# A pooling and state-space layer on eight cores: the scan of four quads cut in three parts, the readout put at its quad's end, and loads and waits put elsewhere

## Chip, cores and metric

The kernel runs on the eight cores of one Trainium2 chip. Each core has its own engines: TensorE (PE in the profile), VectorE (DVE), ScalarE (ACT), GpSimd (POOL) and SyncE (SP, which here only issues DMAs). The metric is the device time of the slowest core, in microseconds (us). Each core owns 128 of the 1024 latent tokens. The cores don't talk: each computes what it needs of all 1280 tokens (256 of context and 1024 latent) itself.

## What is computed

The reference is one layer, cut here to what matters:

```
shift, scale, gate = split(silu(c) @ ada_w + ada_b, 3)          # and the same for the context's c_ctx
h = rmsnorm(x, norm_g) * (1 + scale) + shift                    # 1024 x 2048; hc for the 256 context tokens
proj = h @ in_w                                                 # u_pool | u_ssm | z
pool_out = per group g: (box_mean_w(u_pool) - u_pool) @ pool_w[g], times pool_scale    # w = 2, 4, 8, 16
hs_f, hs_b = complex diagonal scan over all tokens, both ways, started from the context's last state
y = gelu(Re(C h) of both ways + d_skip * u_ssm)
ssm_out = y1 * sigmoid(y2), with y1 | y2 = y @ glu_w + glu_b
x = rmsnorm(x + gate * ((pool_out | ssm_out) * silu(z)) @ out_w, final_g)
```

The state-space part has 64 groups of 16 channels, each with 64 complex states per direction.

## The kernel before

The order of the work on each engine is written out by hand; engines meet only at semaphores, and an engine runs its own list strictly in order. A wait therefore holds all that stands behind it on that engine, DMA issues included.

**Start.** SP loads the tokens as 16 columns of 1280 (eight loads of 1.28 MB, tile y), and then the modulation weights in 64 loads of 0.5 MB (ada_buf, a ring of four; a load waits until the chunk four before it is used). ACT squares each column, PE sums the squares (L487), VectorE makes the inverse norm, PE spreads it over the partitions (spread_rms, L495), ACT evicts it (L812). The modulation is done in four blocks b of 16 chunks; PE multiplies a chunk (L550), ACT and VectorE copy the result rows (L838, L1255), PE turns them into columns (L565), and VectorE makes scale and shift of four columns of y from them. spread_rms stands behind the twelfth chunk of block 0. Between the chunks of blocks 1 to 3, PE does the first twelve of the 16 steps k of pass 0.

**Projection of the state-space inputs.** Three passes p of 16 steps k. Float32 precision is had by three matmuls on two halves of each operand (L501 to L503). For each step ACT makes the high half of the column (L830, L831) and VectorE the low half (L1247, L1248); for every second step they split a chunk of weights (L819, L1240). At a pass's end ACT evicts the sums (L854, tile ust), and SP stores them to memory (u_scr, eight issues an eviction). An eviction waits for the store of the one before it in its buffer. In pass 1, after each step, PE multiplies two of the 32 chunks of the gate's weights (gate_chunk, L529; gate_w, a ring of four that SP fills between its weight loads), and VectorE adds the sum to the bias at the start of pass 2 (L1350). During passes 1 and 2 VectorE and POOL make the pooling windows' means, in pads that POOL sets to zero at the end of pass 0 (L1537). VectorE waits for that ahead of its first split of pass 1. The differences (pdif) are stored to memory (pd_scr) and come back later as dif, four groups of 1 MB.

**Scan stage.** The 64 groups go as NQ = 16 quads of four groups, and four quads form a batch. For each quad q:
- POOL makes a table ET (table), two quads ahead; PE turns it (turn_e, L670), ACT evicts it (E).
- PE makes the states of all slots (states, L680), in the same banks into which it turns the next quad's table. VectorE multiplies them with weights (slots, L1408, L1409; s_read follows), ACT copies the own slot's states (own_states, L952), and only then may PE turn the next table.
- PE makes the taps of the quad's convolution (strips, L705, L709), ACT evicts them (strip, two buffers; L922), and SP lays them out as eight slices a quad (lay_taps, L440) into Mt, four buffers. ACT may overwrite a strip only when its taps are laid.
- VectorE makes the readout tables F for the next quad (L1395 to L1397).

Once a batch, VectorE makes the states that come into the own slot, then the recurrence over it (scan, L1433 to L1448), then the states at its sub-chunks (scanned, L1454 to L1465). ACT lays them out (lay_h, L997, L998), and PE reads them out together with the taps (readout, L728 and L731), whereupon ACT applies the GELU (L988) and PE turns the result (turn_y, L743). In this kernel scan(b) follows the products of quad 4b + 3, scanned(b) those of quad 4b + 4, and the readout stands in quad 4b + 5 between the states and the next turn.

Between these PE does "units" of the z and pooling projections (L609, L619), whose weights SP loads in two halves, three units ahead, into w3 (L406, L410). FILL_BEFORE and STRIP_AT say how many units stand in a quad ahead of the turn and behind the taps. In the trace most quads have one and one; quads 2, 5, 8, 11 and 13 have none ahead of the turn, and quad 12 has two. The pooling units begin with the last unit of quad 9. Loads of dif for the third and fourth pooling group wait until the units before are used (L420).

**Tail.** The readout of the last batch, the GLU, the output projection (24 MB of weights) and the final norm.

The planner's lines that place the units:

```
share = np.cumsum([0] + [(1.2, 0.9, 0.9, 1)[q % QB] if q >= QB else 1 for q in range(NQ - 1)] + [0])
FILL_BEFORE = [min(FILL - 1, int(np.searchsorted(upto, upto[-1] * x / share[-1]))) for x in share]
STRIP_AT = [max(FILL_BEFORE[q], FILL_BEFORE[q + 1] - 1) for q in range(NQ)]
```

## Time and profile before

| | |
|---|---|
| median of three runs | 759.97 us (759.38 to 762.1) |
| the profiled execution | 760.22 us |
| its span, slowest core (core 6) | 758.4 us; the others 745.0 to 755.1 |
| busy: PE, DVE, ACT, POOL | 616.8, 479.8, 245.3, 263.1 us |
| mean granted clock of TensorE, core 6 | 0.913 |
| first column load issued by SP | 2.13 us, behind three small ones |
| pass 0 complete, pass 1, pass 2 | 216, 307, 402 us |
| first states of quads 0, 4, 8, 12 | 407.9, 464.3, 527.3, 595.0 us |
| scan of the last batch ends | 654.2 us |

The profile is of the slowest core, and its times count from the first instruction. The device time holds 1.8 us more than the span. In a row of the timeline the number behind the start is the time that the instruction, or the group of equal instructions, took, and the brackets hold how long its engine had been idle before it and what released it. A granted clock of 1.00 is TensorE's upper level of 2.4 GHz, 0.50 its lower of 1.2 GHz.

### The profile page before, as it was taken

What the parts mean: (1) busy time and instruction counts of PE and PEld (TensorE: products, weight loads), DVE (VectorE), ACT (ScalarE), POOL (GpSimd) and SP (SyncE); (2) the same over time, 40 slices, a digit from 0 to 9 for tenths busy, and PEclk for the clock granted to TensorE, in tenths of its full rate; (3) what the DMA queues carried; (4) which work ended last, traced back from release to release, by engine and by line L of the source; (5) the groups of instructions that cost most, each with busy time, mean ns of one, the idle gap of its engine ahead of it and who ended that gap; (6) DMA issues with size and microseconds to landing.
All of it is one profiled execution on the core that took longest, in us unless ns stands there. A gap on an engine that the chain in (4) does not pass through costs nothing.

```text
span 758.4 us, 12625 instructions; the slowest of 8 cores (745.0 to 758.4 us)
## 1 busy us (share of the span) xinstructions
PE 616.8 (81%) x5008; PEld 401.8 (53%) x5008; DVE 479.8 (63%) x745; ACT 245.3 (32%) x506; POOL 263.1 (35%) x343
## 2 busy tenths in 40 slices
PE   1566798989779999898995987697577987799994
PEld 0010454545656676687784554554466876344441
DVE  6430848791628898799947469978974976600104
ACT  2630403030424444343224342453342354210101
POOL 1000000000013505449298998399399270000000
PEclk9995699999889999999997899799798899899998
DMA  8979797974187989531355667278549543999961
GB/s 245 331 235 288 247 266 244 274 235 141 28 219 184 286 235 290 119 105 43 102 175 138 177 191 207 87 217 222 159 109 287 152 182 80 267 303 317 333 227 55
DMA packets 98292, 151.77 MB, mean 200 GB/s; under 512 B 10805, under 2 KB 74293, under 8 KB 96313
## 3 DMA queue, kind: packets, MB, share of 16 engines
q1 hardware_dynamic: 85114, 136.03, 60.3%
q0 software_dynamic: 1728, 8.39, 3.4%
q10 hardware_dynamic: 11392, 6.56, 3.1%
q8 instruction: 39, 0.64, 0.3%
q14 instruction: 19, 0.16, 0.1%
HBM read 136.26 MB, written 10.49 MB: 193 GB/s over the span
## 4 chain that ended last, share of the span: by engine, by line
PE 53%; DVE 18%; DMA 15%; POOL 4%; SPq 3%; ACT 3%; issue 2%; ACTq 1%; DVEq 0%; POOLq 0%
PE ps L501 7%; PE ps L502 6%; PE ps L503 6%; PE ps L609 6%; DMA y<-in_xT 4%; PE ps L658 4%; PE ps L647 4%; PE ps L550 4%; PE ps L619 4%; DMA ada_buf<-in_ada_mod 4%; PE ps L680 3%; DMA gate_w<-in_ada_gate 3%; PE ps L705 2%; PE ps L792 2%; DVE h_lo L1248 2%
## 5 line engine op out<-in xcount | busy, mean ns | idle before, releaser
L501 PE MATMUL ps<-h_hi,w_hi 128*128 128x512 f32 (+1 forms) x384 | 148.8, 387 | 26.5 <-DVE h_lo L1248 23.6
L502 PE MATMUL ps<-h_lo,w_hi 128*128 128x512 f32 (+1 forms) x384 | 141.7, 369 | 0.0
L503 PE MATMUL ps<-h_hi,w_lo 128*128 128x512 f32 (+1 forms) x384 | 140.7, 366 | 0.0
L501 PEld LDWEIGHTS ps<-h_hi,w_hi 128*128 128x128 f32 x384 | 75.7, 197 | 64.0 <-issue 31.3
L503 PEld LDWEIGHTS ps<-h_hi,w_lo 128*128 128x128 f32 x384 | 75.7, 197 | 11.9
L502 PEld LDWEIGHTS ps<-h_lo,w_hi 128*128 128x128 f32 x384 | 76.1, 198 | 9.9
L1248 DVE SCALAR_TENSOR_TENSOR h_lo<-y,mod,h_hi 128x1024 fp32r<-128x1024 f32 x48 | 70.6, 1471 | 0.0
L609 PE MATMUL ps<-w,h_own 128*128 128x512 f32 x128 | 62.3, 631 | 7.4 <-ACT ust L854 4.4
L1532 POOL DMA_DIRECT2D w_raw<-in_w_ssm x8 | 4.5, 558 | 169.7 <-PE ps L503 169.5
L550 PE MATMUL ps<-ada_buf,cs 128*2 128x256 f32 x512 | 45.9, 456 | 11.7 <-DMA ada_buf<-in_ada_mod 11.0
L831 ACT ACTIVATE h_hi<-y,mod 128x1024 fp32r<-128x1024 f32 x48 | 54.6, 1138 | 0.0
L1408 DVE TENSOR_TENSOR TV<-ps,WT 128x1152 f32<-128x1152 f32 x16 | 21.7, 1357 | 48.8 <-PE ps L680 48.3
L658 PE MATMUL ps<-w,brT 128*128 128x512 f32 x96 | 45.2, 628 | 4.7 <-ACT brT L1010 4.7
L670 PE MATMUL ps<-ident,ET 128*128 128x128 f32 x128 | 21.1, 320 | 34.0 <-ACT Sown L952 31.2
L830 ACT ACTIVATE h_hi<-y,mod 128x256 fp32r<-128x256 f32 x48 | 24.2, 505 | 67.9 <-DVE y L1269 34.5
L487 PE MATMUL ps<-sq,ones 128*32 128x320 f32 x128 | 19.5, 740 | 30.0 <-ACT sq L805 30.0
L1416 DVE TENSOR_REDUCE sred<-TV 128x72 f32<-128x1152 f32 x32 | 41.8, 1348 | 2.3
L1240 DVE TENSOR_TENSOR w_lo<-w_raw,w_hi 128x768 fp32r<-128x768 f32 x24 | 25.5, 1063 | 27.8 <-POOLq L1539 15.9
L1570 POOL TENSOR_TENSOR ET<-TG 128x512 f32<-128x512 f32 x32 | 42.1, 1315 | 2.5
L609 PEld LDWEIGHTS ps<-w,h_own 128*128 128x128 f32 x128 | 24.6, 202 | 33.2 <-issue 32.9
L680 PEld LDWEIGHTS ps<-X,E 128*128 128x128 f32 x256 | 38.3, 198 | 6.4 <-issue 6.1
L819 ACT ACTIVATE w_hi<-w_raw 128x768 fp32r<-128x768 f32 x24 | 20.3, 846 | 63.3 <-PE ps L503 39.3
(249 smaller groups left out, 1062.0 us busy)
## 6 DMA issues: line engine op xcount, KB each, us to landing
ada_buf<-in_ada_mod SPq DMA_DIRECT2D x64, 512.0 KB, 6.0
gate_w<-in_ada_gate SPq DMA_DIRECT2D x32, 512.0 KB, 7.5
w<-in_w_z SPq DMA_DIRECT2D x32, 512.0 KB, 6.7
w<-in_out_w SPq DMA_DIRECT2D x32, 512.0 KB, 15.1
y<-in_xT SPq DMA_DIRECT2D x8, 1280.0 KB, 19.9
w<-in_w_pool SPq DMA_DIRECT2D x16, 512.0 KB, 7.1
w<-in_glu_w SPq DMA_DIRECT2D x16, 512.0 KB, 16.5
w_raw<-in_w_ssm SPq DMA_DIRECT2D x48, 128.0 KB, 4.4
```

The source lines that it names most:

```text
L501: pe.matmul(dst, wh, ah, start=start, stop=False, skip_group_check=True)
L502: pe.matmul(dst, wh, al, start=False, stop=False, skip_group_check=True)
L503: return pe.matmul(dst, wl, ah, start=False, stop=stop, skip_group_check=True)
L550: mm = pe.matmul(ps[32 * q:32 * q + 2, 7, ADA], cs[:, k, :], ada_buf[n % 4][:, q, :], start=k == 0, stop=k == KT - 1)
L609: mm = pe.matmul(ps[:, 7, :], h_own[:, k, :], w[:, NB * kk:NB * (kk + 1)], start=k == 0, stop=k == KT - 1)
L619: mm = pe.matmul(ps[:, 6 + pool_group(i) // 2, PGW * (i % 2):PGW * (i % 2 + 1)], dif[i % 2][:, k, :], w[:, PGW * kk:PGW * (kk + 1)], start ...
L658: mm = pe.matmul(ps[:, n, :], brT[:, i, :], w[:, NB * n:NB * (n + 1)], start=i == 0, stop=False)
L680: mm = pe.matmul(ps[:, g, NC * ri:NC * (ri + 1)], E[:, q % 2, g, ri, :], X[:, s, g, OC * ri:OC * ri + NC], start=True, stop=True)
L831: act.activation(h_hi[s][:, TC:], y[:, k, TC:], ACT.Identity, bias=mod[:, 1, k, 0:1]).then_inc(sm("h_hi_ready"), 1)
L1248: STT(h_lo[s][:, TC:], y[:, k, TC:], mod[:, 1, k, 0:1], hi[:, TC:], ALU.add, ALU.subtract).then_inc(sm("h_ready"), 1)
L1416: e = dve.tensor_reduce(sred[:, i, :, :].rearrange("p g s -> p (g s)"), t.rearrange("p g s c -> p (g s) c"), AX.X, ALU.add)
L1570: link(TT(ET[s][:, ri, :, :, :], t0, t1, op))
```

## The change

- **Start.** ACT now issues the ten small loads. SP issues the column loads at once and puts two modulation weight loads behind each column load but the first. PE does chunks 0 to 13 of block 0 between the sums of squares, chunks 14 and 15 after them, and then spread_rms.
- **Gate.** The first four gate chunks are multiplied after block 3, ahead of steps 12 to 15 of pass 0; SP issues the gate loads 0 to 7 ahead of the weights of pass 1. The last two steps of pass 1 have no chunk.
- **Pads.** VectorE waits for the zeroed pads only ahead of its first write into them.
- **Differences.** The first two groups of dif are loaded ahead of the quads, not ahead of unit 15 (at present in quad 6).
- **Scan.** The incoming states are made after the products of quad 4b + 3 (incoming, into Z), the scan after those of quad 4b + 4, and scanned after those of quad 4b + 5. ACT puts the own states of quad 4b + 4 into a new tile Snew, and copies them into Sown in the next quad.
- **Readout.** It stands at the end of quad 4b + 5, behind taps and units; lay_h and gelu follow it on ACT. SP lays the taps of quads 4b + 4 and 4b + 5 together, behind the unit loads of quad 4b + 5. POOL's turns of the scan's rotation move a quad later.

The order of VectorE's work and of POOL's and all counts of bytes are otherwise as before. The changed lines:

```diff
...
+        Snew = q4("Snew", [128, GQ, 2, OC])
...
+        GATE_FIRST = 4
...
-            for t, src in ((P["lre"], "lam_re"), (P["lim"], "lam_im"), (P["ldt"], "log_dt")):
-                sp.dma_start(t[:, :], a[src]).then_inc(sm("lam_loaded"), 16)
+            def ada_load(n):
+                if n >= 4:
+                    sp.wait_ge(sm("ada_used"), n - 3)
+                sp.dma_start(ada_buf[n % 4][:, :, :], a["ada_mod"][n // KT, n % KT]).then_inc(sm(f"ada_loaded{n % 4}"), 16)
-                if k2 == 0:
-                    sp.dma_start(c_in[:, :, :], a["c_cols"]).then_inc(sm("c_loaded"), 16)
-                    for t, src in ((adab[:, :, :], "adab_cols"), (ng[:, :], "ng_cols"), (rmask[:, :], "row_mask"),
-                                   (omask[:, :], "chunk_mask"), (csel[:, :, :], "ctx_sel"), (dT[:, :], "d_rep")):
-                        sp.dma_start(t, a[src]).then_inc(sm("small_loaded"), 16)
-            for b in range(4):
-                for k in range(KT):
-                    n = KT * b + k
-                    if n >= 4:
-                        sp.wait_ge(sm("ada_used"), n - 3)
-                    sp.dma_start(ada_buf[n % 4][:, :, :], a["ada_mod"][b, k]).then_inc(sm(f"ada_loaded{n % 4}"), 16)
+                if k2 > 0:
+                    ada_load(2 * k2 - 2)
+                    ada_load(2 * k2 - 1)
+            for n in range(14, 4 * KT):
+                ada_load(n)
...
+            for n in range(GATE_FIRST + 4):
+                gate_load(n)
-            for n in range(4):
-                gate_load(n)
...
-                for n in range(2 * k + 4, 2 * k + 6):
+                for n in range(2 * k + GATE_FIRST + 4, 2 * k + GATE_FIRST + 6):
...
-                if u == POOL0 - 2:
-                    sp.wait_ge(sm("pd_stored"), 16 * KT // 4)
-                    sp.wait_ge(sm("h_used"), STEPS)
-                    for g in range(2):
-                        sp.dma_start(dif[g][:, :, :], pd_scr[:, :, pool_group(g), :]).then_inc(sm(f"dif_loaded{g}"), 16)
...
+            sp.wait_ge(sm("pd_stored"), 16 * KT // 4)
+            sp.wait_ge(sm("h_used"), STEPS)
+            for g in range(2):
+                sp.dma_start(dif[g][:, :, :], pd_scr[:, :, pool_group(g), :]).then_inc(sm(f"dif_loaded{g}"), 16)
-                if q < NQ - 1:
+                late = q >= QB and q % QB in (0, 1)
+                if q < NQ - 1 and not late:
+                if late and q % QB == 1:
+                    lay_taps(q - 1)
+                    lay_taps(q)
...
+            def modulate(b, k):
+                n = KT * b + k
+                pe.wait_ge(sm(f"ada_loaded{n % 4}"), 16 * (n // 4 + 1))
+                if k == 0 and b > 0:
+                    pe.wait_ge(sm("mod_evicted"), b)
+                for q in range(4):
+                    mm = pe.matmul(ps[32 * q:32 * q + 2, 7, ADA], cs[:, k, :], ada_buf[n % 4][:, q, :],
+                                   start=k == 0, stop=k == KT - 1)
+                mm.then_inc(sm("ada_used"), 1)
+            pe.wait_ge(sm("cs_ready"), 1)
+                if k >= 3 and k % 2 == 1:
+                    modulate(0, k - 3)
+                    modulate(0, k - 2)
...
-            pe.wait_ge(sm("cs_ready"), 1)
...
-                for k in range(KT):
-                    n = KT * b + k
-                    pe.wait_ge(sm(f"ada_loaded{n % 4}"), 16 * (n // 4 + 1))
-                    if k == 0 and b > 0:
-                        pe.wait_ge(sm("mod_evicted"), b)
-                    for q in range(4):
-                        mm = pe.matmul(ps[32 * q:32 * q + 2, 7, ADA], cs[:, k, :], ada_buf[n % 4][:, q, :],
-                                       start=k == 0, stop=k == KT - 1)
-                    mm.then_inc(sm("ada_used"), 1)
-                    if n == 11:
-                        spread_rms()
-                    if b > 0 and k >= LAG:
+                if b == 0:
+                    modulate(b, KT - 2)
+                    modulate(b, KT - 1)
+                    spread_rms()
+                for k in range(KT if b > 0 else 0):
+                    modulate(b, k)
+                    if k >= LAG:
...
+            pe.wait_ge(sm("mod_evicted"), 4)
+            for n in range(GATE_FIRST):
+                gate_chunk(n)
-            pe.wait_ge(sm("mod_evicted"), 4)
-                gate_chunk(2 * k)
-                gate_chunk(2 * k + 1)
+                for n in range(2 * k + GATE_FIRST, 2 * k + GATE_FIRST + 2):
+                    if n < GATE_CHUNKS:
+                        gate_chunk(n)
...
-                if q % QB == 1 and q > QB:
-                    pe.wait_ge(sm("y_evicted"), q // QB)
...
-                pe.wait_ge(sm("strip_evicted"), QB * b + QB + 1 if b < NBAT - 1 else NQ)
+                pe.wait_ge(sm("strip_evicted"), min(QB * b + QB + 2, NQ))
...
-                if q % QB == 1 and q > QB:
-                    readout(q // QB - 1)
...
+                if q % QB == 1 and q > QB:
+                    readout(q // QB - 1)
...
+            act.dma_start(c_in[:, :, :], a["c_cols"]).then_inc(sm("c_loaded"), 16)
+            for t, src in ((P["lre"], "lam_re"), (P["lim"], "lam_im"), (P["ldt"], "log_dt")):
+                act.dma_start(t[:, :], a[src]).then_inc(sm("lam_loaded"), 16)
+            for t, src in ((adab[:, :, :], "adab_cols"), (ng[:, :], "ng_cols"), (rmask[:, :], "row_mask"),
+                           (omask[:, :], "chunk_mask"), (csel[:, :, :], "ctx_sel"), (dT[:, :], "d_rep")):
+                act.dma_start(t, a[src]).then_inc(sm("small_loaded"), 16)
...
-                if q % QB == 0 and q > 0:
+                if q > QB and q % QB == 1:
-                g0 = GQ * (q % QB)
+                    act.activation(Sown[:, 0:GQ, :, :], Snew[:, :, :, :], ACT.Copy)
+                dst = Snew[:, :, :, :] if q % QB == 0 and q > 0 else Sown[:, GQ * (q % QB):GQ * (q % QB) + GQ, :, :]
-                    e = act.activation(Sown[rows, g0:g0 + GQ, :, :], own[:, :, :, way], ACT.Copy)
+                    e = act.activation(dst[rows, :, :, :], own[:, :, :, way], ACT.Copy)
...
-                if q % QB == 1 and q > QB:
-                    gelu(q // QB - 1)
...
-                if q % QB == 0 and q > 0:
+                if q % QB == 1 and q > QB:
+                    gelu(q // QB - 1)
...
-            dve.wait_ge(sm("pads_zeroed"), 1)
...
+                if n == 0:
+                    dve.wait_ge(sm("pads_zeroed"), 1)
...
-            def scan(b):
+            def incoming(b):
-                dve.wait_ge(sm("own_read"), QB * (b + 1))
-                D1 = TV[:, 0, GQ * NPAST * OC:GQ * NPAST * OC + GB * 2 * NL].rearrange("p (g ri c) -> p g ri c", g=GB, ri=2)
...
-                dve.tensor_reduce(D1[:, :, 0, 0], t[0], AX.X, ALU.add)
-                link(dve.tensor_reduce(D1[:, :, 1, 0], t[2], AX.X, ALU.add))
+                dve.tensor_reduce(Z[:, :, 0, 0], t[0], AX.X, ALU.add)
+                link(dve.tensor_reduce(Z[:, :, 1, 0], t[2], AX.X, ALU.add))
+            def scan(b):
+                D1 = TV[:, 0, GQ * NPAST * OC:GQ * NPAST * OC + GB * 2 * NL].rearrange("p (g ri c) -> p g ri c", g=GB, ri=2)
+                dve.tensor_copy(D1[:, :, :, 0], Z[:, :, :, 0])
+                dve.wait_ge(sm("own_read"), QB * (b + 1))
...
+                if q % QB == QB - 1:
+                    incoming(q // QB)
+                    scan(q // QB - 1)
+                if q % QB == 1 and q > QB:
-                if q % QB == QB - 1:
-                    scan(q // QB)
+            scan(NBAT - 1)
...
-                if q % QB > 0:
-                    turns(q // QB, q % QB - 1)
+                if q % QB == 2:
+                    turns(q // QB, 0)
+                if q % QB == 3:
+                    turns(q // QB, 1)
+                    turns(q // QB, 2)
```

## Rows read from the trace of the kernel before

**Rows 1.** the page: its first line, and the chain that ended last by engine

```profile
span 758.4 us, 12625 instructions; the slowest of 8 cores (745.0 to 758.4 us)
...
PE 53%; DVE 18%; DMA 15%; POOL 4%; SPq 3%; ACT 3%; issue 2%; ACTq 1%; DVEq 0%; POOLq 0%
```

**Rows 2.** busy us by stretch and engine; then PEclk, DMA share, GB/s

```profile
48.00:52.00 4.00, 4.00 (x40) 1.36 (x40) 2.14 (x6) 0.20 (x1) 0.00 (x0) 1.00 0.05 18
68.00:76.00 8.00, 5.72 (x48) 0.94 (x40) 0.00 (x0) 1.43 (x4) 0.00 (x0) 0.50 0.96 271
```

**Rows 3.** timeline from 48 to 78 us: start, duration, engine, line, operation

```profile
49.69 0.49 DVE L1195 TENSOR_SCALAR nrm_v<-ps 128x320 f32<-128x320 f32 x1 [11.74 <-PE ps L487]
...
55.87 0.49 DVE L1097 TENSOR_TENSOR nrm_r<-nrm_r,nrm_t 128x320 f32<-128x320 f32 x1
...
70.27 1.43 ACT L812 ACTIVATE rstd_bc<-ps 128x320 f32<-128x320 f32 x4 [22.06 <-PE ps L495]
...
76.71 0.88 DVE L1255 COPY ada_row<-ps 2x256 f32<-2x256 f32 x2 [20.35 <-PE ps L550]
```

**Rows 4.** busy times of two stretches, and the timeline between passes 0 and 1

```profile
194.00:200.00 6.00, 6.00 (x17) 4.84 (x18) 6.00 (x9) 2.60 (x5) 0.00 (x0) 0.50 0.01 3
221.00:227.00 6.00, 5.82 (x15) 4.68 (x16) 2.89 (x6) 0.00 (x0) 1.04 (x1) 0.50 0.98 221
...
218.53 0.96 DVE L1240 TENSOR_TENSOR w_lo<-w_raw,w_hi 128x768 fp32r<-128x768 f32 x1 [15.86 <-POOLq L1539]
...
227.08 1.09 ACT L854 ACTIVATE ust<-ps 128x512 f32<-128x512 f32 x2 [8.15 <-DMA u_scr<-ust]
```

**Rows 5.** timeline of TensorE and VectorE at the end of pass 1

```profile
302.18 0.61 PE L529 MATMUL ps<-gate_w,cs 128*1 128x256 f32 x8 [0.84 <-DMA gate_w<-in_ada_gate]
...
306.74 1.04 PE L529 MATMUL ps<-gate_w,cs 128*1 128x256 f32 x16
...
307.93 2.79 DVE L1350 TENSOR_TENSOR gate_row<-ps,gate_row 1x512 f32<-1x512 f32 x4 [3.67 <-PE ps L529]
...
316.29 0.80 PE L501 MATMUL ps<-h_hi,w_hi 128*128 128x512 f32 x1 [3.14 <-DVE h_lo L1248]
```

**Rows 6.** timeline of the scan stage, quads 3 to 6, and quad 11

```profile
466.16 1.15 DVE L1442 TENSOR_TENSOR TV<-Sown,R 128x512 f32<-128x512 f32 x1
...
471.49 1.30 DVE L1448 TENSOR_TENSOR_SCAN Z<-D,TV 128x544 f32<-128x544 f32 x1
...
475.83 1.36 DVE L1408 TENSOR_TENSOR TV<-ps,WT 128x1152 f32<-128x1152 f32 x1
...
479.25 1.94 PE L670 MATMUL ps<-ident,ET 128*128 128x128 f32 x8 [9.20 <-ACT Sown L952]
...
485.38 0.42 DVE L1465 TENSOR_TENSOR Hm<-TV 128x256 f32<-128x256 f32 x1
...
486.33 0.63 ACT L997 ACTIVATE H<-Hm 64x512 f32<-64x512 f32 x1
...
486.68 2.34 PE L680 MATMUL ps<-X,E 128*128 128x160 f32 x16
...
499.20 2.34 PE L680 MATMUL ps<-X,E 128*128 128x160 f32 x16
...
593.75 0.69 DVE L1442 TENSOR_TENSOR TV<-Sown,R 128x512 f32<-128x512 f32 x1
```

**Rows 7.** timeline of SP's queue and TensorE, quads 6 to 10; the taps' landing

```profile
517.05 6.38 SPq L416 DMA_DIRECT2D dif<-pd_scr  x2
...
555.11 5.83 SPq L440 DMA_DIRECT2D Mt<-strip  x8
...
573.34 0.58 SPq L420 DMA_DIRECT2D dif<-pd_scr  x1
...
567.24 6.07 PE L619 MATMUL ps<-w,dif 128*128 128x256 f32 x16 [4.16 <-DMA w<-in_w_pool]
...
DMA to landing us min/median/max: 2.0/3.2/7.9
```

## Prediction

> **What bounds the kernel now.** The time is that of the slowest core, so the cores come first: they take 745.0 to 758.4 us, and core 6 sets the end [rows 1]. The page then gives the chain that ended last: 53% TensorE, 18% VectorE, 15% DMA. No engine bounds the whole, so each part of the change is priced where it sits. I read the busy times by stage, then each engine's timeline around every moved line. Four stages matter.
>
> The start is fed by DMA. From 68 to 76 us it is 96% busy, yet for 48 to 52 it is 5% busy [rows 2]: the ring of four weight buffers is full and TensorE frees none before the column sums end. The norm is computed from 49.69 to 56.4 [rows 3], but its spread is evicted only at 70.27, since TensorE does it after the twelfth weight chunk. The first block's columns are copied at 76.71.
>
> The projections are bound by TensorE, with bubbles at the seams: one where VectorE waits 15.86 us for POOL's zeroing, one where it waits 3.67 us for the gate sums [rows 4, 5].
>
> In the scan stage TensorE and VectorE pass one bank group to and fro. Quad 3 holds the whole scan, so the products for quad 4 start at 475.83, with no idle time before them, and TensorE waits 9.20 us [rows 6]. The tail after the last quad is a stream of weights that the change leaves alone.
>
> **The start.** SP's queue loses ten small issues (they go to ACT's) and puts two weight loads after each column load but the first. No byte goes away. Before the last columns stand 12 weight loads where none stood; four of them had landed by then anyway, so eight more (0.524 MB each, 4.2 MB) delay the column sums. At the 271 GB/s of [rows 2] that is 15.5 us, less 1.4 for the three issues that stood ahead of the first column load, which left at 2.13. So the norm starts at 49.7 + 15.5 - 1.4 = 63.8, takes 6.7 and ends at 70.5; spread (1.5) and eviction (1.43) bring the column copy to 73.5, against 76.71 [rows 3]. Gain 3.2. It can't be under 0 unless the interleaved loads run slower than either kind, and the idle DMA of [rows 2] with the 1.4 us bounds it at about 6. ACT's ten issues sit before its first square, which waits for columns anyway.
>
> **Gate chunks ahead of the last four projections of pass 0.** Four of 32 chunks leave pass 1. Two take 0.97 us (the 1.04 us row, net of overlap) [rows 5], so 1.9 us goes. They fill time in which TensorE waits for VectorE to scale the next columns, and cost nothing if their loads land. With the last two steps free of chunks the 0.84 us wait for a gate load [rows 5] goes too: 2.8 in all. SP now waits for four used chunks before it issues the weights of pass 1; behind that wait stand only two weight loads, due 20 us later. After today's gap TensorE runs 194 to 200 at the granted clock 0.50, its lower level of 1.2 GHz [rows 4]; at 2.4 GHz this work would take 3 us less. Whether four thin chunks keep the clock up no row shows: 0 to -3, I take -1.
>
> **The wait on the zeroed pads goes three groups later.** VectorE would be done before TensorE asks, and the gap from 216.3 to 221.2 shrinks by 3.8 us. But the last part of that step needs an eviction that starts only at 227.08, after 8.15 us of waiting for the stores of u [rows 4], which don't move. The stall goes there: TensorE stands some 6 us just before 228 instead of before 221. Today the slow clock that follows a gap is spent ahead of this point (221 to 227 at 0.50, [rows 4]); then it would be spent behind it, worth 3 us. Bounds +3 and -3.8 (if the stores come earlier too); I take +1.5.
>
> **End of pass 1.** The gate sum is ready two steps earlier, so VectorE adds it (2.79 us, [rows 5]) before TensorE arrives. The 3.14 us wait at 316.29 and the half speed after it (until about 319.2, worth 1.4) go: -4.5. Bounds: -3.1, if the clock falls all the same, and -8.5, if the 4 us of waits later in pass 2 go as well.
>
> **First differences loaded early.** Two loads of 1 MB now stand in SP's queue ahead of the first quad's taps and the fourth weight unit. Where they stand now the pair holds the queue 6.38 us [rows 7]. The fourth unit is used 15 us after its issue and lands in 6 to 7 us. Cost +1.5, bounds 0 and +5. Their old stall of 3 us, in quad 7, is hidden behind VectorE's scan today; it counts below.
>
> **The scan in three parts.** Quad 3 keeps the incoming states, 4.9 us (the stretch before 466.16), and loses the scan, 6.6 us (466.16 to 472.8) [rows 6]. Then:
> - Batch 0, quad 4: products start 7.0 us earlier, -7.0. The scan now lies between quad 4's products and quad 5's tables, so quad 5's products wait: from 468.8 on VectorE needs 5.6 for products and sums, 0.3 for a copy, 6.6 and 3.0 for tables, which is 484.3, and TensorE has its states at 481.9. +2.4. ACT's extra copy into Sown (0.3) hides there.
> - Quad 5: the readout used to run between the states and the turn, under the products. Now it comes at the end and needs this chain from the quad's products on: products and sums 5.6, second half of the scan 4.3 (it ends at 485.8), ACT's four copies 2.55 (0.64 each, [rows 6]), readout 1.8, states 2.2, with hand-over 16.9 us. Behind lay_h and gelu on ACT wait the own states of the next quad, due 4 us later, so they cost nothing; if the readout slips, the next turn slips with it. The quad takes 12.5 today (486.68 to 499.20, [rows 6]). +4.4.
> - Batch 1: scan and dif stall together move the products of quad 8 from 535.8 to 527.9, -7.85; the displaced scan gives back 2.9; quad 9 is 13.4 us long today and becomes 16.9, +3.5.
> - Quad 10: today taps go first (5.83 us of SP from 555.11) and a pooling unit's weights come late; TensorE waits 4.16 us and runs that unit at half speed [rows 7]. The new order issues them first. But it also puts the wait at 573.34, for the second pooling unit, ahead of 16 tap issues [rows 7]. Those then land (3.2 us, [rows 7]) some 3 us after ACT wants to overwrite the strips, and the next kept columns queue behind ACT. Period 16.9 against 20.05: -3.15.
> - Batch 2: quad 12 holds three units and is bound by their weights, so the shorter scan gives nothing; quad 13 goes from 11.5 to 16.9, +5.4.
> Together +0.6, as good as nothing: what the split gives, the readout's new place takes. I counted the moved scan at its loaded price of 6.6 us, since POOL, no longer held for 13 us by the finished scan, makes its next table then.
>
> VectorE sharing with POOL is the one price I can weigh twice. The scan's first product took 1.15 us at 466.16, and 0.69 at 593.75, where POOL waits [rows 6]. The Trainium skill, SBUF — State Buffer, section "Who interferes with whom", says that a VectorE instruction with two SBUF operands and a reading GpSimd instruction lock each other out for the whole instruction. By that rule the five instructions could each wait out one of POOL's, and the sum would be 6 us worse; by the row it stays as it is.
>
> **The sum.** -3.2 - 2.8 - 1 + 1.5 - 4.5 + 1.5 + 0.6 = -7.9. The profiled execution took 760.2 around its span of 758.4, the median of the runs shown is 760.0: 752 us. What can be told from no change here is 0.5%, 3.8 us (756.2 to 763.8).
>
> **Rivals.**
> - *Readout hidden.* If the three readout quads pay only the uncovered readout, 1.8 each, 5.4 in place of 13.3, the time is 744. For it: TensorE has a unit in each of them. Against: VectorE's order puts the second half of the scan after that quad's products.
> - *The start gives nothing* because the loads only change places, and the early differences cost 3.5: 752 + 3.2 + 2 = 757. For it: DMA is 96% busy around the gap.
> - *Each scan instruction waits out one of POOL's*: POOL's products take 1.1 to 1.3 us, five of them in two batches (quad 12 has cover) give 6 on top: 758. This is the lock of the Trainium skill's page named above. The rows so far show part of a wait, not a whole one.
> - *Slower.* The late readout leaves TensorE idle over 3 us in each batch, the clock falls for turn, taps, unit and readout, and POOL's tables also fall on the second half of the scan: 3.65 for that half at the loaded ratio of 1.86, and 3.4 for the slow clock, 7 us in each of three batches, 773. It decides once it costs over 3.9 us a batch. Against: the second half was undisturbed in all batches so far.
>
> **How the numbers follow.** The forecast 0.47 (its own range 748 to 756), readout hidden 0.18, the start 0.14, one lock each 0.09, slower 0.12. The range 743.5 to 760 leaves out the slower case and the low end of the second. Faster by over 0.5%: the first two and a part of the next two, 0.69. Within: 0.20. Slower by over: 0.11.
>
> **What would show it.** The first modulation block done near 76 instead of 79 us; no idle DMA near 50; gate chunks near 190; no wait at the start of pass 2; a new wait of TensorE before 228, for the evicted u; quad 4 to 5 near 15 us instead of 22.4, but quads 5, 9 and 13 near 17. I am wrong if those three stay near 13, if the start doesn't move, or if the scan stage as a whole changes by more than 5 us.

## The result: slower by 2.3%, and the profile after

The changed kernel takes 776.31 us (median of 4 runs, 775.5 to 778.6) against 760.77 us for the kernel before in the same session (4 runs, 759.38 to 762.1). The ratio is 1.0226, with the 95% interval 1.0179 to 1.0274: slower beyond the noise, but the interval leaves open whether by more than 2%. In some executions the cores of a die ran at a lower granted clock than in these, and so the experiments below are compared by cores of a like clock. Forecast were 752.0 us and the range 743.5 to 760: the sign is wrong, and the time is 24 us above the forecast.

The profiled execution took 776.04 us around a span of 774.3 us. The cores lie further apart than those of [rows 1], 751.9 to 774.3 us. First the head of its page and the chain that ended last.

```profile
span 774.3 us, 12623 instructions; the slowest of 8 cores (751.9 to 774.3 us)
...
PE 50%; DVE 20%; DMA 14%; POOL 4%; ACT 4%; SPq 4%; issue 3%; DVEq 0%; ACTq 0%; POOLq 0%
```

The shares say little, because they are nearly those of before. The places say more. Core 0 after and core 6 before both send quad 0's states to TensorE at 407.9 us. So the 10 us that were forecast for start, pass 1 and the seams are all missing by then; in the mean of the eight cores quad 0's states even come later, at 403.6 against 401.1. From quad 0's to quad 15's states it takes 230.7 us before and 244.9 after (+14.2), where the forecast had +2.1 (the scan's +0.6 and the early differences' +1.5). From the last batch's scan instruction to the end of the span it is 105.5 and 107.1 (+1.6); in the mean of cores the part behind quad 15's states is no longer than before. The sum, 14.2 + 1.6 = 15.8, is the difference of the two profiled executions: 776.04 - 760.22.

**The start.** VectorE and ScalarE of core 0, then three windows of core 0 of the kind of [rows 2] (start:end and length, busy time of each engine, then the granted clock, the DMA share and GB/s).

```profile
67.65 0.49 DVE L1213 TENSOR_SCALAR nrm_v<-ps 128x320 f32<-128x320 f32 x1 [23.65 <-PE ps L500]
75.95 1.43 ACT L829 ACTIVATE rstd_bc<-ps 128x320 f32<-128x320 f32 x4 [9.79 <-PE ps L511]
77.47 0.88 DVE L1273 COPY ada_row<-ps 2x256 f32<-2x256 f32 x2 [3.14 <-ACT rstd_bc L829]
```

```profile
60.00:64.00 4.00, 1.58 (x16) 0.30 (x8) 0.00 (x0) 0.26 (x1) 0.00 (x0) 0.50 0.78 252
68.00:72.00 4.00, 2.31 (x28) 0.69 (x20) 3.69 (x10) 0.00 (x0) 0.00 (x0) 0.81 0.34 98
76.00:80.00 4.00, 1.02 (x4) 0.93 (x4) 1.24 (x7) 2.81 (x7) 0.00 (x0) 0.50 0.28 115
```

The norm starts at 67.65, not at 63.8, and the block's columns are copied at 77.47, against 76.71 in [rows 3]. The idle DMA near 50 is gone and has come back between 60 and 80: TensorE has used up the whole block and waits for the norm, so the ring of weight buffers stays full. From the norm to the column copy it is 9.8 us, as the forecast had it (63.8 to 73.5); what is late is the norm.

**The seam of passes 0 and 1.** Two of TensorE's waits on core 0, with what released them:

```profile
192.65 1.03 PE L545 MATMUL ps<-gate_w,cs 128*1 128x256 f32 x8 [1.54 <-DMA gate_w<-in_ada_gate]
...
226.82 0.58 PE L517 MATMUL ps<-h_hi,w_hi 128*128 128x256 f32 x1 [5.03 <-ACT ust L871]
```

and ScalarE's eviction that released the second:

```profile
225.68 1.08 ACT L871 ACTIVATE ust<-ps 128x512 f32<-128x512 f32 x2 [6.47 <-DMA u_scr<-ust]
```

The stall of [rows 4] has moved from before 221 to just before 227, as forecast; the next step's first columns are 1.6 us later than before (235.36 against 233.75). From there to the first step of pass 2, pass 1 takes 68.9 us against 74.0. In this stretch TensorE waited 2.4 us for gate loads before, in three waits, and not at all after.

**The end of pass 1.** TensorE, VectorE and POOL around the start of pass 2:

```profile
304.30 0.50 PE L517 MATMUL ps<-h_hi,w_hi 128*128 128x512 f32 x1 [0.23 <-DVE h_lo L1266]
...
316.24 0.80 PE L517 MATMUL ps<-h_hi,w_hi 128*128 128x512 f32 x1 [5.94 <-DVE h_lo L1266]
```

```profile
304.17 2.78 DVE L1368 TENSOR_TENSOR gate_row<-ps,gate_row 1x512 f32<-1x512 f32 x4
306.98 5.00 DVE L1379 COPY pwe<-pw 64x1024 f32<-64x1024 f32 x1
311.99 0.69 DVE L1380 COPY pwe<-pw 64x1024 f32<-64x1024 f32 x1
```

```profile
306.84 4.59 POOL L1623 TENSOR_TENSOR pdif<-pdif,inv_bc 128x2048 f32<-128x2048 f32 x1 [0.18 <-POOL pdif L1618]
```

Pass 2 begins 3.4 us earlier than before (304.30 against 307.71), and its second step starts at 316.24, where [rows 5] has 316.29. The first copy of the powers took 5.00 us and ends half a microsecond behind POOL's product. The copy right behind it, of the same size, took 0.69. Before, the first copy took 1.28 on core 6, where it met the last 0.7 us of that product, and 1.4 to 3.3 on the other seven cores.

**The scan stage.** The time from one quad's states to the next, before (core 6) and after (core 0):

| quad | 0 | 1 | 2 | 3 | 4 | 5 | 6 | 7 | 8 | 9 | 10 | 11 | 12 | 13 | 14 |
|---|---|---|---|---|---|---|---|---|---|---|---|---|---|---|---|
| before | 20.5 | 11.5 | 13.0 | 11.5 | 22.4 | 12.5 | 13.4 | 14.7 | 20.0 | 13.4 | 20.0 | 14.2 | 18.7 | 11.5 | 13.5 |
| after | 20.1 | 15.7 | 14.1 | 11.5 | 16.6 | 17.0 | 13.5 | 11.5 | 13.4 | 23.2 | 17.1 | 15.9 | 18.5 | 20.5 | 16.1 |
| before, mean of 8 cores | 18.9 | 11.5 | 13.0 | 11.5 | 22.2 | 13.7 | 13.5 | 12.8 | 21.3 | 13.4 | 18.9 | 12.7 | 19.3 | 11.8 | 15.4 |
| after, mean of 8 cores | 19.8 | 14.3 | 13.1 | 11.5 | 14.7 | 20.4 | 14.0 | 11.5 | 16.8 | 20.6 | 17.7 | 15.2 | 17.7 | 20.8 | 15.9 |

One core against one other is not enough here, because single quads differ between the cores of one execution. In the means, quads 4 and 5 together are 0.8 us shorter than before, quads 7 to 9 are 1.4 longer, quads 10 to 12 are 0.3 shorter, and quad 13 alone is 9.0 longer. The whole stage is 244.0 us against 229.9 (+14.1).

Quad 9 is the longest on core 0. TensorE, then VectorE, then ScalarE of core 0:

```profile
541.37 2.34 PE L693 MATMUL ps<-X,E 128*128 128x160 f32 x16
...
550.79 1.91 PE L683 MATMUL ps<-ident,ET 128*128 128x128 f32 x8 [3.66 <-ACT Sown L971]
...
561.02 0.65 PE L739 MATMUL ps<-Mt,Xo 128*32 128x64 f32 x16 [2.80 <-ACT H L1017]
...
564.57 2.44 PE L693 MATMUL ps<-X,E 128*128 128x160 f32 x16
```

```profile
541.95 2.08 DVE L1470 TENSOR_TENSOR_SCAN Z<-D,TV 128x544 f32<-128x544 f32 x1
...
547.07 1.36 DVE L1427 TENSOR_TENSOR TV<-ps,WT 128x1152 f32<-128x1152 f32 x1
...
556.61 0.42 DVE L1487 TENSOR_TENSOR Hm<-TV 128x256 f32<-128x256 f32 x1
```

```profile
558.22 0.63 ACT L1016 ACTIVATE H<-Hm 64x512 f32<-64x512 f32 x1
...
560.14 0.63 ACT L1017 ACTIVATE H<-Hm 64x512 f32<-64x512 f32 x1
```

The scan, which now follows quad 8's products, is still running when quad 9's states begin; quad 9's products start 3.4 us after its states have ended. VectorE then needs 10.0 us for products, sums and the second half of the scan, which ends at 557.0. ScalarE first lays the next quad's strip operands and starts the four copies into H 1.2 us later; they end at 560.8. TensorE waits 2.80 us and then reads out until 564.6, 3.6 us in place of the 2.0 of before (489.0 to 491.0 there): the granted clock is 0.57 from 561 to 565. All three readouts together wait 8.5 us for H, and none does before.

Quad 13, where most of the loss is, on core 0:

```profile
616.11 2.34 PE L693 MATMUL ps<-X,E 128*128 128x160 f32 x16
618.48 1.36 DVE L1427 TENSOR_TENSOR TV<-ps,WT 128x1152 f32<-128x1152 f32 x1 [6.24 <-PE ps L693]
...
628.02 0.42 DVE L1487 TENSOR_TENSOR Hm<-TV 128x256 f32<-128x256 f32 x1
...
629.57 1.08 ACT L1029 ACTIVATE pds<-ps 128x512 f32<-128x512 f32 x2 [0.58 <-PE ps L632]
...
630.68 0.63 ACT L1016 ACTIVATE H<-Hm 64x512 f32<-64x512 f32 x1
...
633.48 0.66 PE L739 MATMUL ps<-Mt,Xo 128*32 128x64 f32 x16 [3.95 <-ACT H L1017]
...
636.66 2.44 PE L693 MATMUL ps<-X,E 128*128 128x160 f32 x16
```

Here no scan is in the way: VectorE was idle for 6.2 us before the products. The second half ends 10.0 us after they begin, as in quad 9. But ScalarE first evicts the pooling unit that TensorE has just finished (pds), and the copies into H start 2.2 us after the second half has ended. The readout waits 3.95 us, and takes 3.2.

### The profile page after: what moved, and what is told of

It reads as the page before. It is cut to its first block, busy times and chain, and to the rows that moved or that the text cites. A ratio compares the mean times of both kernels' runs of the same rounds, so it can differ in the third digit from the quotient of the medians.

```text
span 774.3 us, 12623 instructions; the slowest of 8 cores (751.9 to 774.3 us)
## 1 busy us (share of the span) xinstructions
PE 626.3 (81%) x5008; PEld 410.7 (53%) x5008; DVE 480.8 (62%) x749; ACT 246.3 (32%) x509; POOL 263.6 (34%) x343
## 4 chain that ended last, share of the span: by engine, by line
PE 50%; DVE 20%; DMA 14%; POOL 4%; ACT 4%; SPq 4%; issue 3%; DVEq 0%; ACTq 0%; POOLq 0%
PE ps L517 7%; PE ps L518 6%; PE ps L519 6%; PE ps L671 5%; DMA y<-in_xT 5%; PE ps L660 4%; PE ps L622 3%; DMA ada_buf<-in_ada_mod 3%; PE ps L491 3%; PE ps L693 3%; SPq L433 2%; DVE h_lo L1266 2%; PE ps L632 2%; DMA w<-in_w_z 2%; PE ps L803 2%
## 5 line engine op out<-in xcount | busy, mean ns | idle before, releaser
L519 PEld LDWEIGHTS ps<-h_hi,w_lo 128*128 128x128 f32 x384 | 75.8, 197 | 11.8
L622 PE MATMUL ps<-w,h_own 128*128 128x512 f32 x128 | 64.0, 647 | 7.5 <-ACT ust L871 4.7
L491 PE MATMUL ps<-ada_buf,cs 128*2 128x256 f32 x512 | 44.3, 452 | 1.1 <-DVEq L1282 0.6
L693 PE MATMUL ps<-X,E 128*128 128x160 f32 x256 | 41.0, 317 | 4.8 <-ACT Xo L1001 3.4
## 6 DMA issues: line engine op xcount, KB each, us to landing
w<-in_out_w SPq DMA_DIRECT2D x32, 512.0 KB, 11.5
```

The source lines that it names most:

```text
L491: mm = pe.matmul(ps[32 * q:32 * q + 2, 7, ADA], cs[:, k, :], ada_buf[n % 4][:, q, :], start=k == 0, stop=k == KT - 1)
L519: return pe.matmul(dst, wl, ah, start=False, stop=stop, skip_group_check=True)
L622: mm = pe.matmul(ps[:, 7, :], h_own[:, k, :], w[:, NB * kk:NB * (kk + 1)], start=k == 0, stop=k == KT - 1)
L693: mm = pe.matmul(ps[:, g, NC * ri:NC * (ri + 1)], E[:, q % 2, g, ri, :], X[:, s, g, OC * ri:OC * ri + NC], start=True, stop=True)
```

## The experiments

Every experiment alters the kernel before, but for one that says otherwise. The time of the whole program (last column) decides nothing here: for the kernel before alone it lay between 758.4 and 803.0 us. The kernels are compared by the mean span of all cores whose mean granted clock in an execution was at least 0.90, with a 95% interval from their spread. The interval counts the cores of one execution as independent, so it is rather too narrow. A kernel that waits more has fewer such cores, so the choice favours it if anything.

| kernel | mean span, us | cores | against before | program, median us |
|---|---|---|---|---|
| before, first session | 750.1 +- 1.5 | 37 | | 775.75 |
| p_start | 752.0 +- 1.8 | 19 | +1.9 | 774.45 |
| p_gate | 751.5 +- 1.6 | 31 | +1.4 | 763.84 |
| p_scan | 758.3 +- 2.2 | 20 | +8.2 | 784.14 |
| p_dif | 751.5 +- 2.3 | 24 | +1.4 | 766.4 |
| before, second session | 750.0 +- 1.7 | 33 | | 781.42 |
| start_four | 752.7 +- 2.7 | 13 | +2.7 | 779.01 |
| gate_low_first | 750.2 +- 1.9 | 24 | +0.2 | 779.56 |
| scan_in_idle | 747.9 +- 2.6 | 12 | -2.1 | 779.08 |
| late_readout | 753.6 +- 1.7 | 26 | +3.6 | 784.92 |
| the whole change | 762.7 +- 2.7 | 20 | +12.6 | 776.31 |

The four parts that were run alone add up to 1.9 + 1.4 + 8.2 + 1.4 = 12.9, and the whole change gives +12.6 (762.7 against 750.1, from another session; the eight cores of the profiled execution of the kernel before average 750.2). Only p_scan (+8.2) and late_readout (+3.6) stand clear of the intervals, the second barely. So two thirds of the loss are shown to sit in the scan with its readout. Neither the start nor the gate chunks nor the differences gave any gain; whether they cost the 4.7 us that their means add up to is not shown.

**The start alone** (p_start).

```
- sp: lam_re, lam_im, log_dt, c_cols and six small loads on SyncE's queue
+ act: the same ten loads on ScalarE's queue
  for k2 in range(8):
      sp.dma_start(y[... 2 * k2 ...])
+     if k2 > 0:
+         ada_load(2 * k2 - 2); ada_load(2 * k2 - 1)
```

> The kernel before with the start alone changed (small loads on ScalarE's queue, two weight loads behind each column load, their modulation products between the column sums). Theory A, the forecast's term: -3.2 us, last column sums near 64 us, first block's columns copied near 73.5, time near 757. Theory B, read from the trace of the changed kernel: 12 loads and not 8 come in ahead of the norm, and TensorE, that has nothing left in the ring, waits 4 us for the norm; the norm starts near 67.6, the block's columns are copied near 77.5, and the time is 0 to 2 us above before, 760 to 763.

Core 6, VectorE:

```profile
65.89 0.49 DVE L1205 TENSOR_SCALAR nrm_v<-ps 128x320 f32<-128x320 f32 x1 [19.73 <-PE ps L494]
75.70 0.88 DVE L1265 COPY ada_row<-ps 2x256 f32<-2x256 f32 x2 [3.14 <-ACT rstd_bc L822]
```

The norm starts at 65.9 here, at 67.5 on core 7, and TensorE waits 4.47 us for it on core 6. The block's columns come at 75.70, 1.0 us earlier than in [rows 3] and 1.8 earlier than theory B said. In the mean of cores there is no gain (+1.9, within the two intervals). What theory B said of the mechanism is what the rows show: the norm is late and the ring stays full while TensorE waits. Theory A's 3.2 us did not come.

**First weights ahead of the last two column loads** (start_four, everything else as in the kernel before).

```
  for k2 in range(8):
+     if k2 == 6:
+         for n in range(4): ada_load(n)
      sp.dma_start(y[... 2 * k2 ...])
  # TensorE, behind the column sum of k == 13:
+     for n in range(4): modulate(n)
```

> The kernel before with only the first four weights (the ones that had landed before the norm anyway) issued ahead of the last two column loads, and their products ahead of the last two column sums; all small loads stay where they were. Theory B (bytes that come in ahead of the norm delay it, the ring must be freed early enough): the norm starts where it did, 49 to 51, TensorE frees the ring near 43, the 4 us of idle DMA near 50 go, the first block's columns are copied 3 to 5 us earlier, near 73, time 755 to 758. Theory A (the start is bound by something other than the ring, as ScalarE's squares): no change, 760.

Core 6: TensorE's timeline, and the window from 48 to 52 us, its columns as above:

```profile
48.57 2.46 PE L499 MATMUL ps<-sq,ones 128*32 128x320 f32 x16 [7.76 <-ACT sq L823]
50.80 3.05 PE L491 MATMUL ps<-ada_buf,cs 128*2 128x256 f32 x32
```

```profile
48.00:52.00 4.00, 3.43 (x28) 1.00 (x32) 0.00 (x0) 2.94 (x4) 0.00 (x0) 1.00 0.12 49
```

Both theories missed. The idle DMA near 50 stayed (share 0.12), and the norm began at 54.3 to 56.0 on the eight cores, some 5 to 6 us late. The edit put the products behind the column sum that waits for the seventh column load, and that load now stood behind four weights. So the ring was freed only from 51 us on. The products would have had to go one column load earlier. That was not tried.

**Gate chunks and the pads' wait alone** (p_gate).

```
+ for n in range(4): gate_chunk(n)
  for k in range(12, 16): project(0, k)
- dve.wait_ge(sm("pads_zeroed"), 1)        # ahead of the loop over groups
+ if n == 0: dve.wait_ge(sm("pads_zeroed"), 1)
```

> The kernel before with the four gate chunks ahead of the last projections of pass 0 and the wait on the zeroed pads three groups later, nothing else. Theory A, the forecast's terms: -2.8 -1 +1.5 -4.5 = -6.8 us, time near 753, no wait at the start of pass 2. Theory B, read from the trace after: VectorE's copy of the powers table at the start of pass 2 takes 5.0 us in place of 1.3, because GpSimd's 4.6 us product runs the whole time, and the wait of TensorE there is longer, not gone; what pass 1 gains is given back there, time 758 to 761, and the wait for h_lo in the second step of pass 2 is 5 to 6 us.

VectorE of core 3:

```profile
291.80 2.78 DVE L1355 TENSOR_TENSOR gate_row<-ps,gate_row 1x512 f32<-1x512 f32 x4
294.61 5.00 DVE L1366 COPY pwe<-pw 64x1024 f32<-64x1024 f32 x1
299.62 0.69 DVE L1367 COPY pwe<-pw 64x1024 f32<-64x1024 f32 x1
```

TensorE's wait in the second step is 3.0 us on core 0 and 4.8 to 5.9 us on the seven others, where before it is 3.1 to 5.1. Seven of the eight cores have a copy that takes 3.8 to 5.0 us. On core 5 both copies are short (1.47 and 1.71), and the wait is 5.73 us all the same. The whole change shows the same thing on core 4, VectorE, and POOL beside it:

```profile
304.41 1.47 DVE L1379 COPY pwe<-pw 64x1024 f32<-64x1024 f32 x1
305.89 1.71 DVE L1380 COPY pwe<-pw 64x1024 f32<-64x1024 f32 x1
307.75 4.56 DVE L1321 SCALAR_TENSOR_TENSOR pad<-y,rmask,v_run 128x256 f32<-128x256 f32 x1
```

```profile
307.22 4.79 POOL L1623 TENSOR_TENSOR pdif<-pdif,inv_bc 128x2048 f32<-128x2048 f32 x1 [0.18 <-POOL pdif L1618]
```

Here the copies came ahead of the long product, and the instruction behind them, which takes 0.48 us at other times, took 4.56. In these rows the VectorE instruction that meets POOL's long product ends 0.3 to 0.6 us behind it. The gate row does not: one of its two sources is in PSUM, and it takes 2.78 or 2.79 us whether POOL's product runs beside it (before) or not. Before, VectorE waited for the last gate chunk, then added the gate row while POOL's product ran, and the copy met only the rest of the product. With the sum ready earlier, the gate row comes ahead of the product, and work that is shut out stands beside it. So the sum that came earlier for TensorE was paid for with VectorE's time: in the mean of the eight cores the wait in the second step is 5.2 us, against 4.1 before. The Trainium skill, SBUF — State Buffer, section "Who interferes with whom", calls the port pair that VectorE shares with GpSimd an exclusive lock. The 4.56 and 5.00 us of these rows agree with that, for one instruction each time.

**The low part ahead of the gate row** (gate_low_first, on top of p_gate).

```
  low_h(p, k)
- if g == 2 * KT:
+ if g == 2 * KT:
+     continue                 # copies and vertical sums one step later
+ if g == 2 * KT + 1:
      gate_row_out()
```

> The kernel with the gate chunks and the pads' wait as in the change, and at the start of pass 2 VectorE's low part of step (2,1) put ahead of the gate row, the powers copies and the vertical sums. Theory B (a VectorE instruction on two SBUF operands, or a copy, is shut out for the whole of GpSimd's 4.6 us product, and the low part queues behind it): TensorE's wait of 5 to 6 us for h_lo in step (2,1) goes, the instruction that meets the product takes 4.5 to 5 us where nobody waits for it, quad 0 starts 4 to 7 us earlier than in p_gate. Theory A (the copies themselves are slow or the wait belongs to VectorE's amount of work): the wait moves to step (2,2) and is as long, no change.

Core 0, VectorE, POOL and TensorE:

```profile
296.17 2.78 DVE L1355 TENSOR_TENSOR gate_row<-ps,gate_row 1x512 f32<-1x512 f32 x4
298.98 2.26 DVE L1368 COPY pwe<-pw 64x1024 f32<-64x1024 f32 x1
```

```profile
295.34 5.35 POOL L1606 TENSOR_TENSOR pdif<-pdif,inv_bc 128x2048 f32<-128x2048 f32 x1 [0.18 <-POOL pdif L1601]
```

```profile
299.00 0.39 PE L503 MATMUL ps<-h_hi,w_hi 128*128 128x256 f32 x1 [0.57 <-DVE gate_row L1355]
308.45 0.80 PE L503 MATMUL ps<-h_hi,w_hi 128*128 128x512 f32 x1 [3.65 <-DVE h_lo L1253]
```

With the gate row back beside POOL's product only one copy is caught by the end of it, and takes 2.26 us. The wait in step (2,1) is gone, and one of 3.65 us stands in step (2,2), with 0.57 before it; on the eight cores it is 3.3 to 5.0, 4.0 in the mean. From the gate row to the low part that TensorE waits for, VectorE is busy for 12.2 us without a gap (296.17 to 308.40). So both theories hold in part: some 1.2 us of the wait (5.2 in the mean of p_gate less 4.0) were the sharing with POOL. Most of the rest is VectorE's amount of work in these two steps; 1.6 us of it is still the copy's wait for POOL. In the mean of cores the edit is worth 1.3 us against p_gate, less than the intervals.

**The scan in three parts alone** (p_scan).

```
  quad 3:  slots, incoming, tables
  quad 4:  slots, scan, tables             (scan was in quad 3)
  quad 5:  slots, scanned, tables          (scanned was in quad 4)
  TensorE, quad 5: states, unit, turn, strips, readout   (readout was behind the unit)
```

> The kernel before with the scan in three parts, the readout at the end of quads 5, 9 and 13 and the taps of the first two quads of a batch late, but the first differences loaded where they were. Theory A, the forecast's term: +0.6 us, with 0.1 to 1 more or less for the dif stall, time near 761. Theory B, read from the trace after: readout in quads 9 and 13 waits about 4 us for H, and then it, the turn and the strips run at half clock; quads 5, 9 and 13 together are 20 us longer than before and the scan stage (quad 0's to quad 15's states) 8 to 12 us longer, time 768 to 773.

TensorE's waits on core 0, from 395 to 645 us (total, times, longest):

```profile
PE ps L676 <- ACT Sown L958: 24.1, 6, 7.9
PE ps L732 <- ACT H L1004: 8.4, 3, 3.9
```

The scan stage takes 240.4 us in the mean of the six cores with a clock of 0.90 or more (237.0 to 242.7), against 229.9 in the mean of the eight of before, and quads 4 and 5 together 34 to 36 us, as before (34 to 38). Quads 8 and 9 together are 2.7 us longer, and the rest of the loss is quad 13: it takes 20.8 to 22.0 where it took 11.5 to 13.0. The readouts wait 8.4 us for H. The stage is 10.6 us longer, within the +8 to +12 of theory B, with +8.2 in the mean span; quads 5, 9 and 13 are 8.8, 7.3 and 10.0 longer, 26 and not 20 together, and quads 4 and 8 give 14.4 of it back. The forecast's +0.6 did not come.

**The late readout alone** (late_readout).

```
- if q % QB == 1 and q > QB: readout(q // QB - 1)    # behind the first unit
  ... turn, strips, unit
+ if q % QB == 1 and q > QB: readout(q // QB - 1)
- if q < NQ - 1: lay_taps(q)                         # quads 4, 5, 8, 9, ...: late
```

> The kernel before, its scan where it was, with only the readout and the gelu at the end of quads 5, 9 and 13 and the two late taps. Theory B (the late readout costs because H is late, not by its place): H is there long before, no wait of TensorE for H, quads 5, 9 and 13 within 1 us of before, time 758 to 763. Theory A (the place itself costs: turn, taps and the next kept columns wait): quads 5, 9 and 13 are 3 us longer each, time 767 to 771.

Core 0, quad 13:

```profile
602.82 0.98 PE L685 MATMUL ps<-X,E 128*128 128x160 f32 x6
608.80 1.94 PE L675 MATMUL ps<-ident,ET 128*128 128x128 f32 x8 [5.00 <-ACT Sown L955]
610.67 1.80 PE L708 MATMUL ps<-F,BZ 128*16 128x48 f32 x80
...
616.70 0.43 PE L731 MATMUL ps<-Mt,Xo 128*32 128x64 f32 x16
```

No readout waits for H, and each runs at full clock (1.9 us, 616.70 to 618.6). Quads 5 and 9 take 13.5 to 15.0 and 13.5 to 13.7 us on cores 0 to 5, against 12.5 to 15.5 and 13.4 before. Quad 13 takes 16.4 to 17.3, 5.0 us more than before in the mean, and the stage is 234.1 us on these six cores (232.4 to 236.0), +4.2. Quad 12 is 2.5 us shorter (16.8 against 19.3), so quad 13's states come while VectorE is still at the work before it, and part of the 5.0 is moved and not new. Still theory B, that the place costs nothing, is wrong for quad 13: nothing fills the time between states and turn there any more. Before, the readout stood in it; now TensorE waits 5.00 us for the own states (1.52 before), and turn and strips behind that wait take 1.94 and 1.80 in place of 1.06 and 1.08. Of the +8.2 of p_scan, the readout's place (with the late taps) is +3.6, and what is left, 4.6 in the difference of the two means and uncertain by nearly as much, comes with the scan in three parts.

**Scan and second half behind the tables** (scan_in_idle).

```
  slots(q)
+ readout_tables(q + 1)
+ if q % QB == QB - 1: incoming(q // QB)
+ if q % QB == 0 and q > 0: scan(q // QB - 1); scanned(q // QB - 1)
```

> The kernel before with the incoming states in quad 3 and the scan and what follows it in quad 4, each behind the tables of the next quad and not ahead of them; readout, taps and differences as before (the first quad's own states go through the second buffer). Theory B (what the split saves is lost to the late second half and the late readout): quads 4, 8 and 12 are 7 us shorter, quads 5, 9 and 13 0 to 4 us longer, the scan stage 6 to 15 us shorter than before, time 745 to 754. Theory A (VectorE's total work decides, or the weights do): quads 4 and 5 together as long as before, time 758 to 762.

Core 6, TensorE and VectorE:

```profile
488.38 0.66 PE L729 MATMUL ps<-Mt,Xo 128*32 128x64 f32 x16 [5.35 <-ACT H L1001]
```

```profile
462.12 4.73 DVE L1434 TENSOR_TENSOR TV<-Ls,W 128x144 f32<-128x144 f32 x4
...
485.18 0.42 DVE L1471 TENSOR_TENSOR Hm<-TV 128x256 f32<-128x256 f32 x1
```

Quad 4 falls to 18.4 us from 22.4, and quad 5 grows from 12.5 to 17.0: 35.4 together, 34.9 before. VectorE is never idle from 457 to 495, so its own work sets the pair of quads in this order too. That is theory A. The early products are paid for with a TensorE wait of 5.35 us for H and a readout at half clock. The mean of cores is 2.1 us below before, less than the intervals; no gain is shown.

**The early differences alone** (p_dif).

```
  for e in range(6, NEV): u_store(e)
+ for g in range(2): sp.dma_start(dif[g], pd_scr[... pool_group(g) ...])
  # and no such loads at the second unit ahead of the pooling units
```

> The kernel before with the first differences alone loaded early, ahead of the first quad's taps. Theory A, the forecast's term: +1.5 us at quad 1, and up to 3 us back at quad 7, time 757 to 762. Theory B, read from the trace after: on five of eight cores quad 1 is 4 to 7 us longer, because TensorE waits near 3 us for a z unit's second half, the clock falls, and ScalarE waits for the C columns; quad 7 is 0 to 3 us shorter on the cores where the stall was seen; time 761 to 765.

In the whole change four of eight cores had a quad 1 of 15.7 to 18.1 us (11.5 before). On core 0 SyncE's queue held the second half of a z unit's weights until 429.4, TensorE waited 2.77 us for it, and that unit took 5.09 us in place of 3.6. Here only core 7 shows it (15.2), and quads 0 and 1 together are 32.3 us in the mean of the cores, against 30.4 before. The +1.4 in the mean span is less than the intervals, and why some cores of the whole change lose 4 to 7 us there stays open.

## Why the prediction was wrong, step by step

Core 0 after is held against core 6 before. The measured parts are +0.8, +0.8, -5.0, +3.4, +14.2 and +1.6, and add up to the 15.8 us.

- **Start, forecast -3.2, measured +0.8.** The step that failed is "four of them had landed by then anyway, so eight more delay the column sums". The norm starts 18.0 us late and not 14.1. When the last columns landed, 13.5 MB had come in before (at 45.75) and 19.3 MB after (at 63.71): 5.8 MB more, eleven loads and not eight. Twelve weight loads stood ahead of the last columns, and four more were issued before these had landed. At 303 GB/s, the mean rate up to then, that is 19 us, of which the earlier first issues give back some 1. The two errors of that term partly cancel: at this rate its eight loads would have been 13.8 us, and 15.5 came from the lower rate of 271.
- **Gate chunks, -2.8 and clock -1; measured -5.0 for pass 1** (68.9 against 74.0). Right in kind, and larger: 2.4 us of waits for gate loads went, where the forecast counted 0.84. The four early chunks are not free, though: TensorE waits 0.88, 1.54 and 0.31 us for their loads, and the last four steps of pass 0 start 1.2 us later.
- **Pads' wait, +1.5; measured at most +1.6** (235.36 against 233.75, of which 0.8 was there after the start). The stall moved to the eviction of u, as said.
- **End of pass 1, -4.5; measured +3.4** (from the first to the second step of pass 2 it takes 11.9 us against 8.6). The failed step is "The 3.14 us wait at 316.29 and the half speed after it go". The wait grew to 5.94. The sum for the gate row was indeed early, and VectorE's 3.67 us wait for it went. But the copies and vertical sums behind it now stand beside POOL's long product, and one of them waits it out. So all but 1.6 of what pass 1 had gained is given back here. p_gate shows it alone, and gate_low_first that another order moves the wait.
- **Early differences, +1.5; measured +4.2 at quad 1 on core 0**, within its bound of 5, +2.8 in the mean of cores and +1.4 when run alone.
- **Scan, +0.6; measured about +10 for the stage** (244.9 - 230.7, less the 4.2 of quad 1), and +10.6 in p_scan, where it stands alone. The sum for batch 0 held: by the chain of the forecast quads 4 and 5 take 17.8 and 16.9 (the "near 15" among its signs leaves out its own +2.4), 34.7 together, and the mean is 35.0. Its parts held only on core 0 (16.6 and 17.0; 14.7 and 20.4 in the mean). Quad 10 came as forecast on core 0 (17.1 against 16.9). The steps that failed are the sizes "quad 9 becomes 16.9" and "quad 13 goes to 16.9". The chain itself is the one that the rows show, and its largest term is right: VectorE's products and second half take 10.0 us on every core, where the forecast had 5.6 and 4.3. Three terms make quad 9 of core 0 (23.2) and quad 13 of core 0 (20.5) longer: the displaced scan ahead of the products, 3.4 and 0 (the forecast had 2.9 for it, in quad 8); ScalarE's own work ahead of H, 1.2 and 2.2; and a readout that follows TensorE's idle time at a lower clock, 3.6 and 3.2 us in place of the forecast's 1.8. In the mean of cores quads 5, 9 and 13 are 20.4, 20.6 and 20.8. Against the forecast's terms the means are 3.6 over in quad 13 (+9.0, forecast +5.4), 2.8 over in quads 7 to 9 (+1.4, forecast -1.45) and 2.9 over in quads 10 to 12 (-0.3, forecast -3.15): the gain counted for quad 10 comes in part, and quad 11 is 2.5 us longer, which the forecast did not have. The moved scan was not the dear part that the forecast took it for: it was priced at 6.6 us, and took 3.5 or 3.6 in 18 of 24 cases.
- **The rival "slower"** named this mechanism: late readout, TensorE idle over 3 us, slow clock, 7 us a batch, 773. It had 0.12. That the time came out near its 773 is in part luck. p_scan shows 8.2 us in the mean span and not 21, and not batch by batch: quads 4 and 5 cost nothing, quads 7 to 9 cost 1.4 us, and nearly all of the rest is in quad 13. TensorE's waits for H are 1.7, 2.8 and 3.95 us on core 0. By itself this would not have reached 773; the forecast gains that failed to come account for the rest. *Readout hidden* is ruled out by the waits for H. *Each scan instruction waits out one of POOL's* is ruled out as the cause: the first three scans take 3.5 to 7.9 us before and 3.5 to 7.0 after, so the scan's sharing with POOL has not grown. *The start gives nothing* was right in itself.
- **What stays open:** why the cores of the whole change lie 22 us apart, how much of the 4 to 7 us in quad 1 belongs to the joint effect of the early differences and the new start, and how the +4.6 divides between the displaced scan, ScalarE's order and the clock, since no run changes one of these alone.

## What to carry to other kernels

Before an instruction is moved earlier, look at what runs beside it now: the gate row lost nothing beside POOL's long product, and what took its place there was shut out until the product's end. Where an engine is never idle in a stretch, another order mostly moves the wait for it; count its work over the pair of steps first. A result that an engine needs late in a step passes through every other engine's list: count what stands ahead of it there, as ScalarE's evictions stood ahead of H. And hold the mean of all cores against the mean of all cores before one core's row is called the cause. A filler such as the readout is worth its time where TensorE would otherwise idle; at the end of a step it is added in full, and it runs at the clock that the idle time before it has left. In a start fed by DMA, count all bytes that come in by the milestone, also of loads that are issued behind it, and ask what frees the ring next.

## What the runs showed of the hardware

A VectorE instruction on SBUF that met a GpSimd product of 128x2048 ended only behind it: 5.00 us for a copy whose twin takes 0.69, and 4.56 for an instruction that takes 0.48 elsewhere. The gate row, with one of its two sources in PSUM, did not wait (2.78 or 2.79 either way). Sixteen matmuls of the readout take 0.41 to 0.43 us at full clock, also behind waits of TensorE of 1.71 and 2.41 us, and 0.65 to 0.72 behind waits of 2.80, 3.95 and 5.35 us; behind waits of 3.24 us both occur, on different cores of one execution. Which of the two it is shows in the granted clock: 0.57 from 561 to 565 us, behind the wait of 2.80.
